# Turning the q/k tiles on the TensorE instead of with DMA transposes, in the first phase of a hybrid attention layer

## The chip, the cores and the metric

The kernel runs on one core of a Trainium2 chip. The metric is device time in microseconds (us) of the whole program. Engines are named as in the profile: PE (TensorE matmul; PEld its weight load), DVE (VectorE), ACT (ScalarE), POOL (GpSimd), and SP (SyncE), which issues DMAs here.

## The reference

One encoder layer for 2048 tokens of width 1024. The input is RMS-normalised and multiplied with one combined weight `w_in` (1024 x 2464). The result is split into eight parts:

```python
proj = einsum('bsd,dn->bsn', rms_norm(h, norm_in), w_in)
a_q, a_k, a_v, a_g, b_cq, b_ckv, b_kr, b_g = split(proj, ...)   # 512 128 128 512 384 256 32 512
q, k = rope(rms_norm(a_q)), rope(rms_norm(a_k))                 # 8 and 2 heads of 64
qb = rms_norm(b_cq) @ w_uq                                      # 4 heads of 96
kvb = rms_norm(b_ckv) @ w_ukv                                   # 4 heads of 64 + 128
qb, kb = per-head rms_norm, rope on the last 32 channels        # kb: 64 of kvb and 32 of b_kr
y = concat(attention(q, k, v) * silu(a_g), attention(qb, kb, vb) * silu(b_g))
out = h + y @ w_out
```

So per token there are 1408 columns of q and k after norm and rotation: 640 of group A (8 q heads and 2 k heads of 64) and 768 of group B (4 q heads and 4 k heads of 96).

## The kernel before

Every float32 factor is split into a high and a low float16 part, and a product is made of three float16 products (high·high, high·low, low·high).

There are three phases, one after the other. Phase 1 makes q, k, v and the gates, 16 tiles of 128 tokens; phase 2 is the attention; phase 3 gates, multiplies with `w_out` and adds the input. Only phase 1 changes. Its loop runs over 8 pairs of tiles (h = 0, 1); the first and last pair are written out, the other six are a hardware loop. Each engine has its own in-order program, and semaphores join them. The order of a tile on each engine sets everything that follows:

- PE, tile t: `cq`, `ckv`, `aq`, `akv` (products of xT with column blocks of `w_in`, 24 matmuls each), the transposes of the latents (10), `ag`, then `uq`, `ukv0`, `ukv1` from the transposed latents, the transposes of the next tile's x (16, L659), and `bg`. All products go through a ring of three PSUM banks, so a product waits for the evacuation three products back.
- ACT, tile t: `x_hi(t+1)` (square, sqrt, and after the DVE's reciprocal the high half of x), `z_hi(t-1)` (the high half of the 1408 finished q/k columns, L392 and L393), the evacuations of `cq` and `ckv`, the latent norm (L426 to L437), the evacuations of `aq`, `akv`, `ag`, `uq`, `ukv0`, `ukv1`, the square of all 1408 columns (`sq`, L461), the high half of v, two square roots, and the evacuation of `bg`.
- DVE, tile t: the reciprocal for x, `z_lo(t-1)` (L514, L515), `x_lo(t+1)` (L502), the latents' low half (L542, L544), the copies of transposed latents and x (L547, L549, L508), and then the long chain on R, the 1408 columns: sums of `sq`, the norm factors, gains and rotation (L559 to L609). `z_hi(t)` can start when it is over.
- SP, tile t: loads of the rotation table and x, then `turn_z(t-1)`: two DMA transposes, `zh` and `zl`, into `zT`, chunks of 128 columns. A group B head has 96 columns, so it is put into a slot of 128, with 32 zero columns. Then, for h = 0, `store_z` of the pair before (14 DMAs out of `zT`), and the stores of v and of the gate.

After the last tile, z has to be split, turned and stored, and the last gate stored, before phase 2 starts.

Of the kernel before, what the change touches and what calls it, by code (L numbers as in the profile page):

```python
# [19 lines left out]
F16 = mybir.dt.float16  # L20
ALU = mybir.AluOpType
ACT = mybir.ActivationFunctionType
AX = mybir.AxisListType.X

P = 128
# [4 lines left out]
HB, NOPE, ROPE, DVB = 4, 64, 32, 128  # L30
DB = NOPE + ROPE
# [10 lines left out]
CAK, CBQ, CBK, NZ = 512, 640, 1024, 1408  # L42


NCH = 5 + 2 * HB
NZP = NCH * P

ONE = 64.0

# [30 lines left out]
def phase1(nc, early, x, w_in, w_uq, w_ukv, g_in, g_cq, g_ckv, g_heads, trig, eye, QA, QBd, KBd, VA, VB, G):  # L80
    with ExitStack() as ctx:
# [12 lines left out]
        gcq = sb("gcq", [P, 3])  # L94
        gckv = sb("gckv", [P, 2])
        gains = sb("gains", [P, NZ])
        ident = sb("ident", [P, P], F16)
        eps = sb("eps", [P, 1])
        xin = sb("xin", [P, 2, D])
# [3 lines left out]
        xh = sb("xh", [P, D], F16)  # L103
        xl = sb("xl", [P, D], F16)
        junk = sb("junk", [P, D])
        eye32 = junk[:, 0:P]
        xT = sb("xT", [P, 2, 2, KT, P], F16)
        cq32 = sb("cq32", [P, RQ])
        ckv32 = sb("ckv32", [P, RKV + ROPE])
# [16 lines left out]

        ring = [ps(f"ring{i}", [P, 512]) for i in range(3)]
        xtp = [ps(f"xtp{i}", [P, KT, P], F16) for i in range(2)]
        trp = [ps(f"trp{i}", [P, KT, P], F16) for i in range(2)]

        s_const = sem("const_loaded")
        s_gains = sem("gains_loaded")
# [22 lines left out]
        s_rc = sem("rope_chain")  # L155
        s_zh = sem("z_hi")
        s_zl = sem("z_lo")
        s_zth = sem("z_hi_turned")
        s_ztl = sem("z_lo_turned")
        s_zst = sem("zT_stored")  # L160
        s_v32 = sem("v_raw")
        s_vhi = sem("v_hi")
# [23 lines left out]

            return turn(t, name) % 3 if isinstance(t, int) else ORDER[name] % 3

        def latent_heads(z):

            return z[:, CBQ:].rearrange("p (h d) -> p h d", d=P)[:, :, 0:DB]

        def head_rows(r):

            return r[:, CBQ:].rearrange("p (h d) -> p h d", d=DB)

        xt = x.rearrange("b (t p) d -> (b t) p d", p=P)
        trt = trig.rearrange("(t p) c -> t p c", p=P)
# [47 lines left out]
        def _(sp):  # L246
            sp.dma_start(xin[:, 0, :], xt[0]).then_inc(s_x[0], 16)
            sp.dma_start(gin[:, :], g_in.rearrange("l (k p) -> (l p) k", p=P), allow_slow_non_contiguous=True).then_inc(s_const, 16)
            sp.dma_start(eye32, eye).then_inc(s_const, 16)
            sp.dma_start(gcq[:, :], g_cq.rearrange("l (k p) -> (l p) k", p=P), allow_slow_non_contiguous=True).then_inc(s_const, 16)  # L250
            sp.dma_start(gckv[:, :], g_ckv.rearrange("l (k p) -> (l p) k", p=P), allow_slow_non_contiguous=True).then_inc(s_const, 16)
            for n in range(len(pieces)):
# [14 lines left out]
            def tile(i, h, first, last):  # L267
                t = i * 2 + h
                if not (last and h == 1):

                    if not (first and h == 0):
                        sp.wait_ge(s_rc, t * RC)
                    sp.dma_start(trg[:, 1 - h, :], trt[t + 1]).then_inc(s_trig[1 - h], 16)
                if not last:

                    sp.wait_ge(s_dx, t * 2 + 2)
                    sp.dma_start(xin[:, h, :], xt[t + 2]).then_inc(s_x[h], 16)
                if t > 0:
                    turn_z(t - 1)
                if h == 0 and not first:  # L280

                    sp.wait_ge(s_zth, t * 16)
                    sp.wait_ge(s_ztl, t * 16)
                    store_z(i - 1)
                if last and h == 1:
                    store_g(T14)
                sp.wait_ge(s_vhi, t + 1)
                sp.wait_ge(s_vlo, t + 1)
                sp.dma_start(VA[t], va[:, :, :]).then_inc(s_vst, 16)
                sp.dma_start(VB[t], vb[:, :, :]).then_inc(s_vst, 16)  # L290
                if not last:
                    store_g(t)
                if first and h == 1:
                    sp.wait_ge(s_whi, rows_before[-1])
                    sp.wait_ge(s_wlo, rows_before[-1])

            def turn_z(t):

                h, pr = t % 2, t // 2
                cols = slice(P * h, P * h + P)  # L300
                if t == 0:
                    sp.wait_ge(s_ones, 4)
                elif h == 0:
                    sp.wait_ge(s_zst, pr * ZST)
                    sp.wait_ge(s_kst, pr * KST)
                sp.wait_ge(s_zh, t + 1)
                sp.dma_start_transpose(zT[:, 0:NCH, cols], zh[:, :]).then_inc(s_zth, 16)
                sp.wait_ge(s_zl, t + 1)
                sp.dma_start_transpose(zT[:, NCH:, cols], zl[:, :]).then_inc(s_ztl, 16)

            def store_g(t):

# [22 lines left out]
                    sp.dma_start(KBd[s].rearrange("h pr r t -> pr r h t")[pr],  # L335
                                 zT[0:DB, NCH * s + 9:NCH * s + 13, :]).then_inc(s_zst, 16)

            for t in range(TILES):
                tile(t // 2, t % 2, t < 2, t >= T14)
            sp.wait_ge(s_zst, (PAIRS - 1) * ZST)  # L340
            first_q()
            turn_z(T15)
            sp.wait_ge(s_zth, TILES * 16)
            sp.wait_ge(s_ztl, TILES * 16)
            store_z(PAIRS - 1)
            store_g(T15)
            sp.wait_ge(s_q0, 96)
# [6 lines left out]
        @block.gpsimd  # L354
        def _(pool):
            pool.memset(va[:, :, 2 * DA:2 * DA + 1], 1.0).then_inc(s_ones, 1)
            pool.memset(vb[:, :, 2 * DVB:2 * DVB + 1], 1.0).then_inc(s_ones, 1)
            for z in (zh, zl):
                pool.memset(z[:, CBQ:].rearrange("p (h d) -> p h d", d=P)[:, :, DB:], 0.0).then_inc(s_ones, 1)
            pool.wait_ge(s_whi, rows_before[-1])  # L360
            pool.wait_ge(s_wlo, rows_before[-1])
            for g in range(GA):
                pool.memset(early.ka_up[g][0:64, :], ONE)
                pool.memset(early.qa_ml[g][0:64, :], 0.0)

        @block.scalar
        def _(act):
# [20 lines left out]
            def z_hi(t, h):  # L388
                act.wait_ge(s_rc, t * RC + RC)
                if not zero(t):  # L390
                    act.wait_ge(s_zth, t * 16)
                act.activation(zh[:, 0:CBQ], R[:, h, 0:CBQ], ACT.Copy)  # L392
                act.activation(latent_heads(zh), head_rows(R[:, h, :]), ACT.Copy).then_inc(s_zh, 1)  # L393

            whole = lambda r: r

# [6 lines left out]
            def split_hi(n):  # L403

                raw, src, gain, hi, lo = pieces[n]
                for b in range(2):
                    act.wait_ge(s_w[slots[n]][b], turns[n] * 16 + 16)
                    for k in range(depth[n])[half(n, b)]:
                        act.activation(hi[:, k, :], raw[:, k, :], ACT.Copy, scale=gain[:, k:k + 1]).then_inc(s_whi, 1)

            def tile(i, h, first, last):
# [43 lines left out]
                         (kb[:, 2 * n:2 * n + 2, 0:NOPE], lambda r: heads(r)[:, :, 0:NOPE]))  # L455
                if new:
                    split_hi(7)
                act.wait_ge(s_ring, turn(t, "ukv1") + 1)
                if not (first and h == 0):
                    act.wait_ge(s_hsum, t * 2)  # L460
# [12 lines left out]
                    gate(t, "bg")  # L473

            act.wait_ge(s_const, 64)
            act.activation(ident[:, :], eye32, ACT.Copy).then_inc(s_ident, 1)
            act.wait_ge(s_ident, 1)
            act.wait_ge(s_eps, 1)
            x_hi(0, 0)
            for n in range(5):  # L480
# [1 line left out]
            loop(act, lambda i, first, last: [tile(i, h, first, last) for h in range(2)])  # L482
            gate(T15, "ag")
            z_hi(TILES - 1, 1)
            act.wait_ge(s_zth, TILES * 16)
            act.wait_ge(s_ztl, TILES * 16)
            keep_k(act, PAIRS - 1, s_klast)
            gate(T15, "bg")

# [1 line left out]
        def _(dve):  # L491
# [18 lines left out]
            def z_lo(t, h):  # L510
                dve.wait_ge(s_zh, t + 1)
                if not zero(t):
                    dve.wait_ge(s_ztl, t * 16)
                dve.tensor_tensor(zl[:, 0:CBQ], R[:, h, 0:CBQ], zh[:, 0:CBQ], ALU.subtract)  # L514
                dve.tensor_tensor(latent_heads(zl), head_rows(R[:, h, :]), latent_heads(zh), ALU.subtract).then_inc(s_zl, 1)  # L515

            def split_lo(n):

# [105 lines left out]
        def _(pe):  # L624
# [37 lines left out]
            def transpose_latents(t, new):  # L662
# [5 lines left out]
                for b, (c0, nk) in enumerate(((0, 3), (RQ, 2))):  # L668
# [2 lines left out]
                            last = pe.transpose(trp[b][:, s * nk + k, :], src[:, c0 + k * P:c0 + (k + 1) * P], ident[:, :])  # L671
                    last.then_inc(s_ltp, 1)

            def tile(i, h, first, last):
                t = i * 2 + h
                new = first and h == 0
                pe.wait_ge(s_xt, t * 2 + 2)
                proj_in(t, h, "cq", new)
                proj_in(t, h, "ckv", new)
                proj_in(t, h, "aq", new)  # L680
                proj_in(t, h, "akv", new)
                transpose_latents(t, new)
                if last and h == 1:
                    proj_in(T14, 0, "bg", False)
                else:
                    proj_in(t, h, "ag", new)
                pe.wait_ge(s_lt, t + 1)
                steps = [[(latT[:, k, :], uq_hi[:, k, :]), (latT[:, k, :], uq_lo[:, k, :]), (latT[:, 3 + k, :], uq_hi[:, k, :])]
                         for k in range(3)]
                project(t, "uq", 384, "uq", steps, new)  # L690
                for n in range(2):
                    cols = slice(384 * n, 384 * n + 384)
                    steps = [[(latT[:, 6 + k, :], ukv_hi[:, k, cols]), (latT[:, 6 + k, :], ukv_lo[:, k, cols]),
                              (latT[:, 8 + k, :], ukv_hi[:, k, cols])] for k in range(2)]
                    project(t, f"ukv{n}", 384, "ukv", steps, new)
                if not (last and h == 1):
                    transpose_x(t + 1, 1 - h)
                if not last:
                    proj_in(t, h, "bg", new)

            pe.wait_ge(s_ident, 1)
            transpose_x(0, 0)
            loop(pe, lambda i, first, last: [tile(i, h, first, last) for h in range(2)])
            proj_in(T15, 1, "ag", False)
            proj_in(T15, 1, "bg", False)


# [699 lines left out]
```

## Time and profile before

| | |
|---|---|
| Time, median of 3 runs | 1674.78 us (1674.67 to 1677.39) |
| The profiled execution's own time | 1674.67 us |
| Its span, first to last instruction | 1672.5 us |
| PE busy, share of the span | 94% |
| DVE, ACT, POOL busy | 71%, 65%, 34% |
| Mean granted clock of PE | 0.979 of full speed |
| Phase 1 | up to 532.0 us |

A busy share is an average over three phases; the change lies in the first 532 us, so what matters is which engine sets the pace there, and what waits at its end.

### The profile page before, as it was taken

What the parts mean: (1) busy time and instruction counts of PE and PEld (TensorE: products, weight loads), DVE (VectorE), ACT (ScalarE), POOL (GpSimd) and SP (SyncE); (2) the same over time, 40 slices, a digit from 0 to 9 for tenths busy, and PEclk for the clock granted to TensorE, in tenths of its full rate; (3) what the DMA queues carried; (4) which work ended last, traced back from release to release, by engine and by line L of the source; (5) the groups of instructions that cost most, each with busy time, mean ns of one, the idle gap of its engine ahead of it and who ended that gap; (6) DMA issues with size and microseconds to landing.
All of it is one profiled execution on the core that took longest, in us unless ns stands there. A gap on an engine that the chain in (4) does not pass through costs nothing. (4 is left out here: it accounts for less than half of the span.)

```text
span 1672.5 us, 38256 instructions
## 1 busy us (share of the span) xinstructions
PE 1566.9 (94%) x13808; PEld 914.9 (55%) x13808; DVE 1181.3 (71%) x1664; ACT 1083.8 (65%) x1410; POOL 565.4 (34%) x478
## 2 busy tenths in 40 slices
PE   5899999999993799999999999999999999869998
PEld 2456555565551355665566556656665665534444
DVE  6665464654644889988998899889888988443322
ACT  8444444444431588888888888888888888643322
POOL 0100000000000356666666566656666665600000
PEclk9999999999996899999999999999999999979999
DMA  8343343353246422432243224322432243045563
GB/s 299 94 113 92 92 127 88 100 127 92 79 98 144 150 64 64 92 79 62 59 95 79 62 59 95 79 62 59 95 78 63 59 95 75 15 151 184 168 193 109
DMA packets 296351, 166.77 MB, mean 100 GB/s; under 512 B 118256, under 2 KB 279536, under 8 KB 296304
## 3 DMA queue, kind: packets, MB, share of 16 engines
q1 hardware_dynamic: 295824, 165.97, 38.2%
q8 instruction: 27, 0.44, 0.1%
q10 hardware_dynamic: 480, 0.20, 0.0%
q14 instruction: 20, 0.16, 0.0%
HBM read 109.85 MB, written 40.92 MB: 90 GB/s over the span
## 5 line engine op out<-in xcount | busy, mean ns | idle before, releaser
L940 POOL TENSOR_TENSOR p_pl<-p_p,p_ph 128x512 f16<-128x512 f32 x384 | 502.0, 1313 | 789.7 <-ACT p_ph L976 729.8
L991 DVE TENSOR_REDUCE p_part<-p_mx 128x2 f32<-128x1024 f32 x384 | 468.3, 1220 | 86.2 <-PE p_mx L1067 68.3
L967 ACT ACTIVATE p_p<-p_st 128x1024 f32<-128x1024 f32 x384 | 391.3, 1019 | 125.9 <-PE p_st L1099 68.1
L639 PE MATMUL p_ring<-p_w_hi,p_xT 128*128 128x512 f16 (+3 forms) x1536 | 389.2, 339 | 13.5 <-DVE p_w_lo L522 10.3
L976 ACT ACTIVATE p_ph<-p_p 128x1024 f16<-128x1024 f32 x336 | 355.3, 1057 | 18.3
L1019 DVE TENSOR_TENSOR p_pl<-p_p,p_ph 128x512 f16<-128x512 f32 x384 | 325.8, 849 | 10.3 <-ACT p_ph L976 9.4
L639 PE MATMUL p_ring<-p_w_lo,p_xT 128*128 128x512 f16 (+3 forms) x768 | 260.2, 339 | 0.0
L639 PEld LDWEIGHTS p_ring<-p_w_hi,p_xT 128*128 128x128 f16 x1536 | 151.1, 98 | 136.0 <-issue 12.9
L1131 PE MATMUL p_acc<-p_vas,p_ph 128*128 128x129 f16 x2048 | 207.9, 221 | 0.0
L1132 PE MATMUL p_acc<-p_vas,p_pl 128*128 128x65 f16 x2048 | 201.0, 193 | 0.0
L1131 PEld LDWEIGHTS p_acc<-p_vas,p_ph 128*128 128x128 f16 x2048 | 180.6, 97 | 36.4 <-issue 14.3
L1098 PE MATMUL p_st<-early 128*128 128x512 f16 x512 | 194.7, 380 | 0.0
L1099 PE MATMUL p_st<-early 128*128 128x512 f16 x512 | 194.6, 380 | 0.0
L1132 PEld LDWEIGHTS p_acc<-p_vas,p_pl 128*128 128x128 f16 x2048 | 181.4, 98 | 13.5
L1135 PE MATMUL p_acc<-p_vbs,p_ph 128*128 128x129 f16 x1024 | 185.9, 221 | 0.0
L1137 PE MATMUL p_acc<-p_vbs,p_pl 128*128 128x129 f16 x1024 | 184.6, 222 | 0.0
L1136 PE MATMUL p_acc<-p_vbs,p_ph 128*128 128x128 f16 x1024 | 184.2, 219 | 0.0
L1356 PE MATMUL p_po<-p_w_hi,p_yT 128*128 128x512 f16 x512 | 158.8, 383 | 8.7 <-ACT p_yT L1282 4.3
L1067 PE MATMUL p_mx<-early 64*128 64x512 f16 x512 | 104.4, 404 | 45.7 <-DVE p_kb L1041 24.5
L1135 PEld LDWEIGHTS p_acc<-p_vbs,p_ph 128*128 128x128 f16 x1024 | 100.9, 99 | 50.4 <-issue 39.9
L639 PEld LDWEIGHTS p_ring<-p_w_lo,p_xT 128*128 128x128 f16 x768 | 75.5, 98 | 53.6 <-issue 0.5
L508 DVE COPY p_xT<-p_xtp 128x1024 f16<-128x1024 f16 x32 | 20.7, 686 | 117.8 <-PE p_xtp L659 117.8
(130 smaller groups left out, 2027.4 us busy)
## 6 DMA issues: line engine op xcount, KB each, us to landing
p_vbs<-scratch_vb SPq DMA_DIRECT2D x16, 1028.0 KB, 6.1
p_xin<-in_x SPq DMA_DIRECT2D x16, 512.0 KB, 3.8
scratch_g<-p_g SPq DMA_DIRECT2D x16, 512.0 KB, 2.6
p_kb<-scratch_kb SPq DMA_DIRECT2D x32, 256.0 KB, 5.3
p_gt<-scratch_g SPq DMA_DIRECT2D x16, 512.0 KB, 4.7
p_xr<-in_x SPq DMA_DIRECT2D x16, 512.0 KB, 4.1
out<-p_res SPq DMA_DIRECT2D x16, 512.0 KB, 3.0
early<-in_w_in SPq DMA_DIRECT2D x6, 1024.0 KB, 7.0
```

The source lines that it names most:

```text
L639: last = pe.matmul(ring_t[:, 0:w], a, b, start=(k == 0 and m == 0), stop=(k == len(steps) - 1 and m == len(terms) - 1))
L940: pool.tensor_tensor(pl[:, s % NP, 1, :], p32[:, s % N32, QB:], ph[:, s % NP, 1, :], ALU.subtract).then_inc(s_lop, 1)
L967: act.activation(p32[:, s % N32, :], st[:, s % 2, :, :].rearrange("p a b -> p (a b)"), ACT.Exp, scale=scale).then_inc(s_exp, 1)
L976: act.activation(ph[:, s % NP, :, :].rearrange("p a b -> p (a b)"), p32[:, s % N32, :], ACT.Copy).then_inc(s_hi, 1)
L991: dve.tensor_reduce(part[:, e // MPAIRS % 3, 2 * c:2 * c + 2], mx[:, :, :], AX, ALU.max).then_inc(s_red, 1)
L1019: dve.tensor_tensor(pl[:, s % NP, 0, :], p32[:, s % N32, 0:QB], ph[:, s % NP, 0, :], ALU.subtract).then_inc(s_lo, 1)
L1098: pe.matmul(out, ka_hl[g][:, keys], qa_hh[g][:, :], start=True, stop=False)
L1099: end = pe.matmul(out, ka_up[g][:, keys], qa_ml[g][:, :], start=False, stop=True)
L1131: pe.matmul(a, hi, vas[:, t, g, :], start=new, stop=False, skip_group_check=True)
L1132: last = pe.matmul(a[:, DA:], lo, vas[:, t, g, DA:], start=False, stop=end, skip_group_check=True)
L1135: pe.matmul(a, hi, vbs[:, t, DVB:], start=new, stop=False, skip_group_check=True)
L1137: last = pe.matmul(a, lo, vbs[:, t, DVB:], start=False, stop=end, skip_group_check=True)
```

## The change

The two DMA transposes per tile go. In their place PE transposes the 26 chunks (13 of `zh`, 13 of `zl`) against the identity into PSUM, in four groups, one bank each, and ACT copies each group to `zT`. A third PSUM bank is taken for it (`trp` 2 to 3, which makes 8 banks used). The chunks of group B heads start every 96 columns in the unpadded `zh`/`zl` (each reads 128 columns, of which 96 are used), so `z_hi` and `z_lo` become one operation of 1408 columns each, instead of two. The eye gets a tensor of its own.

Where the new work stands in the order: on PE, in tile t, groups 0 to 2 of tile t-1 come between `ukv1` and the transposes of x, group 3 after these, ahead of `bg`. On ACT the four copies come after the evacuation of `ukv1` and ahead of `sq`. At the end the last tile's 26 transposes stand between `ag` and `bg`.

```diff
-NCH = 5 + 2 * HB
-NZP = NCH * P
+CHUNKS = [128 * c for c in range(5)] + [CBQ + DB * c for c in range(8)]
+NZP = CHUNKS[-1] + P
+NCH = len(CHUNKS)
...
+        eye32 = sb("eye32", [P, P])
-        eye32 = junk[:, 0:P]
-        trp = [ps(f"trp{i}", [P, KT, P], F16) for i in range(2)]
+        trp = [ps(f"trp{i}", [P, KT, P], F16) for i in range(3)]
+        ZG = [(0, 7), (7, 13), (13, 20), (20, 26)]
...
 SP
-                if t > 0:
-                    turn_z(t - 1)
                 if h == 0 and not first:
-                    sp.wait_ge(s_zth, t * 16)
-                    sp.wait_ge(s_ztl, t * 16)
+                    sp.wait_ge(s_zt, t * 4)
                     store_z(i - 1)
...
-                sp.dma_start_transpose(zT[:, 0:NCH, cols], zh[:, :]).then_inc(s_zth, 16)
-                sp.dma_start_transpose(zT[:, NCH:, cols], zl[:, :]).then_inc(s_ztl, 16)
...
-            for t in range(TILES):
-                tile(t // 2, t % 2, t < 2, t >= T14)
+            loop(sp, lambda i, first, last: [tile(i, h, first, last) for h in range(2)])
...
 ACT
-                act.activation(zh[:, 0:CBQ], R[:, h, 0:CBQ], ACT.Copy)
-                act.activation(latent_heads(zh), head_rows(R[:, h, :]), ACT.Copy).then_inc(s_zh, 1)
+                act.activation(zh[:, 0:NZ], R[:, h, :], ACT.Copy).then_inc(s_zh, 1)
+            def z_evac(t, h, pair):
+                for n, (a, b) in enumerate(ZG):
+                    act.wait_ge(s_zp, t * 4 + n + 1)
+                    if n == 0 and h == 0 and pair is not None:
+                        act.wait_ge(s_zst, pair * ZST)
+                        act.wait_ge(s_kst, pair * KST)
+                    act.activation(zT[:, a:b, P * h:P * h + P], trp[n % 3][:, 0:b - a, :], ACT.Copy).then_inc(s_zt, 1)
...
                 if new:
                     split_hi(7)
+                else:
+                    z_evac(t - 1, 1 - h, i if h == 1 and not first else None)
                 act.wait_ge(s_ring, turn(t, "ukv1") + 1)
...
             gate(T15, "ag")
             z_hi(TILES - 1, 1)
-            act.wait_ge(s_zth, TILES * 16)
-            act.wait_ge(s_ztl, TILES * 16)
+            z_evac(TILES - 1, 1, None)
+            act.wait_ge(s_zt, TILES * 4)
             keep_k(act, PAIRS - 1, s_klast)
             gate(T15, "bg")
 DVE
-                dve.tensor_tensor(zl[:, 0:CBQ], R[:, h, 0:CBQ], zh[:, 0:CBQ], ALU.subtract)
-                dve.tensor_tensor(latent_heads(zl), head_rows(R[:, h, :]), latent_heads(zh), ALU.subtract).then_inc(s_zl, 1)
+                dve.tensor_tensor(zl[:, 0:NZ], R[:, h, :], zh[:, 0:NZ], ALU.subtract).then_inc(s_zl, 1)
 PE
+            def transpose_z(t, after, groups):
+                if groups[0] == 0:
+                    pe.wait_ge(s_zh, t + 1)
+                    if after is not None:
+                        pe.wait_ge(s_lt, after)
+                for n in groups:
+                    a, b = ZG[n]
+                    if n == 2:
+                        pe.wait_ge(s_zl, t + 1)
+                    if n == 3:
+                        pe.wait_ge(s_zt, t * 4 + 1)
+                    for j in range(a, b):
+                        c0 = CHUNKS[j % NCH]
+                        src = zh if j < NCH else zl
+                        last = pe.transpose(trp[n % 3][:, j - a, :], src[:, c0:c0 + P], ident[:, :])
+                    last.then_inc(s_zp, 1)
...
                 proj_in(t, h, "aq", new)
+                if not new:
+                    if not (first and h == 1):
+                        pe.wait_ge(s_zt, t * 4 - 4)
                 proj_in(t, h, "akv", new)
...
+                if not new:
+                    transpose_z(t - 1, t + 1, (0, 1, 2))
                 if not (last and h == 1):
                     transpose_x(t + 1, 1 - h)
+                if not new:
+                    transpose_z(t - 1, t + 1, (3,))
                 if not last:
                     proj_in(t, h, "bg", new)
...
             proj_in(T15, 1, "ag", False)
+            transpose_z(TILES - 1, None, (0, 1, 2, 3))
             proj_in(T15, 1, "bg", False)
```

Left out: GpSimd clears 32 columns of `zh` and `zl` at the start where it cleared four slots of 32, and PE waits for that once.

## Rows read from the trace of the kernel before

**Rows 1.** The page's slices, each 1/40 of the span: PE busy in tenths.

```profile
PE   5899999999993799999999999999999999869998
```

**Rows 2.** Busy time by stretch, one steady tile: window, length, engines, PEclk, DMA share, GB/s.

```profile
204.48:234.36 29.88, 29.88 (x193) 17.60 (x191) 16.50 (x32) 13.53 (x32) 0.00 (x0) 1.00 0.45 108
```

**Rows 3.** Line L659, transposes of x's high half, 60 to 520 us: min/median/max ns, first to last start.

```profile
L659 PE MATMUL p_xtp<-p_ident,p_xh x112: 219/219/219, 85.0 to 473.8; 128*128 128x128 f16 x112
```

**Rows 4.** Timeline of PE, a steady tile: start, length, engine, line, operation, tensors, shapes, count.

```profile
234.36 0.61 PE L659 MATMUL p_xtp<-p_ident,p_xh 128*128 128x128 f16 x8
...
235.25 0.38 PE L639 MATMUL p_ring<-p_w_hi,p_xT 128*128 128x512 f16 x1
...
254.97 0.27 PE L639 MATMUL p_ring<-p_w_hi,p_xT 128*128 128x256 f16 x1
255.11 0.33 PE L671 MATMUL p_trp<-p_ident,p_lat_hi 128*128 128x128 f16 x3
```

**Rows 5.** Timeline of ACT, the same tile and the start of the next.

```profile
234.84 0.27 ACT L385 ACTIVATE p_R<-p_ring 128x128 f32<-128x128 f32 x1
235.15 1.38 ACT L461 ACTIVATE p_sq<-p_R 128x1408 f32<-128x1408 f32 x1
...
248.37 0.72 ACT L392 ACTIVATE p_zh<-p_R 128x640 f16<-128x640 f32 x1
248.99 0.83 ACT L393 ACTIVATE p_zh<-p_R 128x768 f16<-128x768 f32 x1
249.73 0.47 ACT L385 ACTIVATE p_cq<-p_ring 128x384 f32<-128x384 f32 x1
250.10 0.40 ACT L385 ACTIVATE p_ckv<-p_ring 128x288 f32<-128x288 f32 x1
```

**Rows 6.** Timeline of DVE, the same stretch.

```profile
241.76 1.63 DVE L587 TENSOR_TENSOR p_R<-p_R,p_gains 128x1408 f32<-128x1408 f32 x1
...
249.95 0.82 DVE L514 TENSOR_TENSOR p_zl<-p_R,p_zh 128x640 f16<-128x640 f32 x1 [2.67 <-ACT p_zh L393]
250.69 0.95 DVE L515 TENSOR_TENSOR p_zl<-p_R,p_zh 128x768 f16<-128x768 f32 x1
...
254.53 0.48 DVE L544 SCALAR_TENSOR_TENSOR p_lat_lo<-p_ckv,p_lstat,p_lat_hi 128x256 f16<-128x256 f32 x1
```

**Rows 7.** Timeline of ACT in phase 3: float16 copies out of PSUM.

```profile
1503.93 1.92 ACT L1282 ACTIVATE p_yT<-p_tp 128x1024 f16<-128x1024 f16 x2
```

**Rows 8.** Timeline of all engines, last tile of phase 1 and the phase's end.

```profile
492.35 0.33 PE L671 MATMUL p_trp<-p_ident,p_lat_hi 128*128 128x128 f16 x3 [1.48 <-issue]
...
501.50 0.38 PE L639 MATMUL p_ring<-p_w_hi,p_xT 128*128 128x512 f16 x1
...
502.29 1.38 ACT L461 ACTIVATE p_sq<-p_R 128x1408 f32<-128x1408 f32 x1
...
511.64 0.38 PE L639 MATMUL p_ring<-p_w_hi,p_xT 128*128 128x512 f16 x1
...
514.28 0.74 ACT L392 ACTIVATE p_zh<-p_R 128x640 f16<-128x640 f32 x1 [6.74 <-DVE p_R L609]
...
515.77 1.32 SPq L307 DMA_TRANSPOSE p_zT<-p_zh  x1
...
521.74 1.50 SPq L331 DMA_DIRECT2D scratch_qa<-p_zT  x2
...
527.67 0.53 SPq L314 DMA_DIRECT2D scratch_g<-p_g  x1
```

**Rows 9.** Waits of SP's queue, 100 to 535 us: total us, times, longest.

```profile
SPq L352 <- DMA scratch_g<-p_g: 3.2, 1, 3.2
```

**Rows 10.** Busy time by stretch, as rows 2: around PE's pause between the phases.

```profile
514.00:516.00 2.00, 0.00 (x0) 0.00 (x0) 0.47 (x2) 1.47 (x2) 0.00 (x0) 0.89 0.00 0
...
555.00:556.00 1.00, 0.03 (x2) 0.03 (x2) 0.92 (x1) 0.00 (x0) 0.00 (x0) 0.50 0.57 70
...
559.00:560.00 1.00, 1.00 (x3) 0.32 (x3) 1.00 (x1) 0.97 (x2) 0.00 (x0) 0.52 1.03 426
```

More of the change, by code:

```diff
@@ L157, in phase1 @@
         s_zl = sem("z_lo")
-        s_zth = sem("z_hi_turned")
-        s_ztl = sem("z_lo_turned")
+        s_zp = sem("zT_in_psum")
+        s_zt = sem("zT_in_sbuf")
         s_zst = sem("zT_stored")
@@ L187, in bank @@
             return turn(t, name) % 3 if isinstance(t, int) else ORDER[name] % 3
[L189 to L195, printed above, removed]
+        ZG = [(0, 7), (7, 13), (13, 20), (20, 26)]
         xt = x.rearrange("b (t p) d -> (b t) p d", p=P)
@@ L248, in _ @@
             sp.dma_start(gin[:, :], g_in.rearrange("l (k p) -> (l p) k", p=P), allow_slow_non_contiguous=True).then_inc(s_const, 16)
-            sp.dma_start(eye32, eye).then_inc(s_const, 16)
+            sp.dma_start(eye32[:, :], eye).then_inc(s_const, 16)
             sp.dma_start(gcq[:, :], g_cq.rearrange("l (k p) -> (l p) k", p=P), allow_slow_non_contiguous=True).then_inc(s_const, 16)
@@ L295, in tile @@
                     sp.wait_ge(s_wlo, rows_before[-1])
[L297 to L306, printed above, removed]
-                sp.dma_start_transpose(zT[:, 0:NCH, cols], zh[:, :]).then_inc(s_zth, 16)
-                sp.wait_ge(s_zl, t + 1)
-                sp.dma_start_transpose(zT[:, NCH:, cols], zl[:, :]).then_inc(s_ztl, 16)
             def store_g(t):
@@ L336, in store_z @@
                                  zT[0:DB, NCH * s + 9:NCH * s + 13, :]).then_inc(s_zst, 16)
-            for t in range(TILES):
-                tile(t // 2, t % 2, t < 2, t >= T14)
+            loop(sp, lambda i, first, last: [tile(i, h, first, last) for h in range(2)])
             sp.wait_ge(s_zst, (PAIRS - 1) * ZST)
             first_q()
-            turn_z(T15)
-            sp.wait_ge(s_zth, TILES * 16)
-            sp.wait_ge(s_ztl, TILES * 16)
+            sp.wait_ge(s_zt, TILES * 4)
             store_z(PAIRS - 1)
@@ L357, in _ @@
             pool.memset(vb[:, :, 2 * DVB:2 * DVB + 1], 1.0).then_inc(s_ones, 1)
-            for z in (zh, zl):
-                pool.memset(z[:, CBQ:].rearrange("p (h d) -> p h d", d=P)[:, :, DB:], 0.0).then_inc(s_ones, 1)
+            pool.memset(zh[:, NZ:], 0.0).then_inc(s_ones, 1)
+            pool.memset(zl[:, NZ:], 0.0).then_inc(s_ones, 1)
             pool.wait_ge(s_whi, rows_before[-1])
@@ L390, in z_hi @@
                 if not zero(t):
-                    act.wait_ge(s_zth, t * 16)
-                act.activation(zh[:, 0:CBQ], R[:, h, 0:CBQ], ACT.Copy)
-                act.activation(latent_heads(zh), head_rows(R[:, h, :]), ACT.Copy).then_inc(s_zh, 1)
+                    act.wait_ge(s_zp, t * 4)
+                act.activation(zh[:, 0:NZ], R[:, h, :], ACT.Copy).then_inc(s_zh, 1)
[6 more added lines that the diff above has]
+                    act.activation(zT[:, a:b, P * h:P * h + P], trp[n % 3][:, 0:b - a, :], ACT.Copy).then_inc(s_zt, 1)
             whole = lambda r: r
@@ L475, in _ @@
             act.wait_ge(s_const, 64)
-            act.activation(ident[:, :], eye32, ACT.Copy).then_inc(s_ident, 1)
-            act.wait_ge(s_ident, 1)
+            act.activation(ident[:, :], eye32[:, :], ACT.Copy).then_inc(s_ident, 1)
             act.wait_ge(s_eps, 1)
@@ L512, in z_lo @@
                 if not zero(t):
-                    dve.wait_ge(s_ztl, t * 16)
-                dve.tensor_tensor(zl[:, 0:CBQ], R[:, h, 0:CBQ], zh[:, 0:CBQ], ALU.subtract)
-                dve.tensor_tensor(latent_heads(zl), head_rows(R[:, h, :]), latent_heads(zh), ALU.subtract).then_inc(s_zl, 1)
+                    dve.wait_ge(s_zp, t * 4)
+                dve.tensor_tensor(zl[:, 0:NZ], R[:, h, :], zh[:, 0:NZ], ALU.subtract).then_inc(s_zl, 1)
             def split_lo(n):
@@ L701, in _ @@
             pe.wait_ge(s_ident, 1)
+            pe.wait_ge(s_ones, 4)
             transpose_x(0, 0)
```

## The prediction

> **What bounds the kernel now.** I read the page's slices first, then a steady tile of phase 1 as one stretch, then the three engines' timelines of that tile, and last the phase's end. The slices show PE busy at 9 tenths through phase 1, with a hole only near 532 us, where the phases meet [rows 1]. A steady tile takes 29.88 us, and PE is busy in all of it at full clock, while DVE works 16.5 us and ACT 13.5 us [rows 2]. So whatever is put on PE in a tile is paid in full, and an engine with half its time free looks harmless. But each engine works in order, so the second thing to read is how late ACT and DVE deliver. I count from T, the moment when PE leaves `ukv1` for the transposes of x: 234.36 [rows 4].
>
> From T a chain runs through both engines: the evacuation of `ukv1`, `sq` on ACT at 235.15, the R chain on DVE, x_hi, z_hi at 248.37, the evacuation of `cq` at 249.73 [rows 5], z_lo at 249.95, x_lo, the latents' norm, and their low half, which ends at 254.53 + 0.48 = 255.01 [rows 6], T + 20.65. PE transposes the latents at 255.11; its last matmul before started at 254.97 and takes 0.11 of issue (256 columns at 2.4 GHz), so it was free at 255.08 [rows 4]. The chain arrives 0.07 us ahead of PE. There is no slack in it: the tile is bound by PE and by this chain at once. That is the reading on which the forecast rests.
>
> **The change part by part.**
>
> PE's new work: 26 transposes a tile. The 16 of x go from 234.36 to 235.25, 0.0556 us each, though one is shown 0.219 long [rows 3, 4]; they are pipelined. 26 x 0.0556 = 1.45 us a tile, at full clock.
>
> The Trainium skill (TensorE: Matmul & The Clock Gate, Part 4) gives about 275 ns for a 128x128 transpose in one kernel's context, and says that the full clock doesn't engage for them; by it the 26 would take 7.15 us. The rows above show 56 ns from one to the next, and PEclk 1.00 over the tile.
>
> ACT's new work: two copies of 896 columns and two of 768, PSUM to SBUF, float16. The nearest row is the same kind of copy with 1024 columns in phase 3: two in 1.92 [rows 7]. ACT takes 0.86 ns a column (`sq`, 1408 columns, 1.38; z_hi's first part, 640, 0.72 [rows 5]), and the next operation starts 0.10 before the last one's end even with a wait between (cq at 249.73 for 0.47, ckv at 250.10 [rows 5]). One of 1024 is then 1.01; 896 give 0.90 and 768 give 0.80, together 3.40, less 4 x 0.10 = 3.0 us. From below, no overlap lost and a shorter write would give 2.8; from above, no overlap and 0.1 for each wait gives 3.8. I take 3.0.
>
> Are the groups ready in time? Group 0 is issued at T + 0.39 and readable about 0.2 later, just as ACT comes free at 235.0 (the R part of `ukv1` starts at 234.84 and hands on 0.17 later). Groups 1 and 2 are out by T + 1.1, ahead of their copies. Group 3 follows the transposes of x, at T + 2.0, and needs the copy of group 0, done at T + 1.6; its own copy is due at T + 3.0. So ACT is never short of work: `sq` moves from 235.15 to 235.0 + 3.0 = 238.0, by 2.85 us.
>
> What is late next: everything behind `sq`. The sums wait for it, R for the sums, x_hi, z_hi, cq, z_lo and the latents follow in order, and nothing in between waits for anything slower (`bg`, x's square and its root are done before R is). So the latents come 2.85 us later, less two small gains: z_hi as one operation takes 1.38, as `sq` does, and one hand-over less, instead of 1.45 (248.37 to 249.82 [rows 5]), z_lo takes 1.63, as the other 1408-column operation, instead of 1.69 (249.95 to 251.64 [rows 6]). Chain: +2.85 - 0.15 = +2.7. PE arrives only 1.45 later. It must wait 2.7 - 1.45 - 0.07 = 1.2 us ahead of the latents' transposes, and a tile lasts 29.88 + 2.63 = 32.5 us. The ring wait of `akv` for `cq`'s evacuation stays covered: it ends at 250.20 + 2.75 = 252.95 against PE's arrival at 252.56 + 1.45 = 254.0.
>
> How many: the transposes of x start at 85.0 in tile 1 and at 473.4 in tile 14 (the last of its eight at 473.8 [rows 3]), 13 periods of 29.88. 13 x 2.63 = 34.2. From tile 14 to 15 PE skips `bg` and already waits for the latents (1.48 idle [rows 8]), so that interval takes the whole +2.7.
>
> The end, counted from the last T, 501.50 [rows 8]. Before: sq at +0.79, zh starts at +12.78, the DMA transposes start at +14.27, and zT is there at +20.24. After: zh starts at 12.78 + 2.85 = 15.6 and ends at 17.0, zl ends at 18.65. PE has been idle since about +7, and before, the grant fell to the lower level within 4 us after PE's last work at 512.0 [rows 8, 10], so I price the transposes at 0.11: group 0 out at 18.0, copied by 18.9, group 1 by 19.6, group 2 (19.5, readable at 19.7) by 20.6, group 3 by 21.3. zT is ready 1.05 later than before. SP's eight stores take 521.74 to 527.67 = 5.93, and the gate's store comes then, at 27.2. But the gate needs `bg`, and `bg` now stands behind the 26 transposes: it starts at +20.1, not right behind `ag`. In phase 2 dense work from 556.0 on was granted full clock at about 560 [rows 10]; with 4 us at the lower level 9 of its matmuls take 3.9 and the other 15 take 3.2, its end is at 27.6, evacuated (0.6) by 28.2. The gate's store moves from +26.17 to +28.2, and the phase ends with it (SP waits 3.2 for it [rows 9]): +2.0. Bounds: +1.05 (SP's queue alone) and +5.3 (all of `bg` at the lower level).
>
> Costed at nothing: the removed DMA transposes (PE and the chain never wait for them in the loop; two issues less on SP). The 14 z stores move behind the copies, to T + 3.9; at 5.93 / 8 = 0.74 each they hold SP's queue for some 10 us, and v's store and the gate's behind them go out by T + 15, where their buffers are wanted again more than 10 us later, in the next tile. Were this cover gone, each us beyond it would be paid in every second tile. The wait for 32 zero columns, the eye's own tensor, SP's hardware loop: none on the path.
>
> Sum, against the profiled 1674.67: 34.2 + 2.7 + 2.0 = 38.9, so 1713.6. The profiled run is 0.1 below the median, which changes nothing.
>
> **Rivals.**
>
> - No stall, PE's work alone: the chain has slack that I don't see, or ACT's copies run beside the PE transposes enough. Then 13 x 1.45 + 2.7 + 2.0 = 23.6, 1698.3. For it: ACT is idle for half the tile. Against it: the 0.07 us at 255.0.
> - Heavier copies: ACT doesn't overlap them, or writing blocks of 128 with gaps costs more: 3.4 to 3.8 instead of 3.0, 14 x 0.4 to 0.8 more, 1719 to 1725. Against it: the cq/ckv row.
> - Transposes that don't overlap, 0.219 each as their own length says: groups 0 to 2 take 4.4, x another 0.9, group 3 another 1.3, its copy ends at 7.4 and `sq` moves by 6.6: 14 x 6.45 + 4 = 94, 1769. The clock gate page's figure lies beyond this length. Against it: the 16 of x in 0.89.
> - Not slower: the loop hides all of it and the end decides, where PE and ACT turn z in 21.3 - 17.0 = 4.3 us, against 521.74 - 515.75 = 6.0 before [rows 8], if `bg` too is ready in time. That gains 1.7, 1672.9. It decides from the point where the loop costs less than 1.7 / 13 = 0.13 us a tile, so both PE's 1.45 and the chain's 2.7 would have to be covered. Against it: PE is 100% busy at PEclk 1.00 over the tile [rows 2], so there is no idle time to put 1.45 us into.
>
> **How the numbers follow.** Forecast 0.74, no stall 0.11, heavier copies 0.10, unpipelined transposes 0.02, not slower 0.03. The range goes from just below the no-stall case to the upper end of the heavier copies, 1696 to 1725; my own case with the bounds of its copies (2.8 to 3.4) and of the end is 1710 to 1722. A difference of 0.2% (3.3 us) is about what can be told from no change. Slower: all but the last case, 0.97; same 0.02, faster 0.01.
>
> **What would show it.** In the profile after: a tile period of 32.5 us; PE's waits, none in the loop before, a group of some 1.2 us x 13 ahead of the latents' transposes (L671 before), released by the latents; x transposes at T + 1.1, four ACT copies of 0.9 and 0.8, `sq` 3.6 us after T instead of 0.8; PE at the lower clock from its first z transposes of the last tile into `bg`; phase 2 starting at about 571. A period near 31.3 without waits would make the no-stall rival right; copies much over 1 us, or transposes more than 0.06 apart, the others. I am wrong too if phases 2 and 3, with unchanged code, change their length.

## The result, and the profile after

| | before | after |
|---|---|---|
| Time, median | 1675.99 us (1674.67 to 1677.39, 4 runs) | 1713.39 us (1712.44 to 1714.27, 4 runs) |
| Ratio, with its 95% interval | | 1.0224 (1.0209 to 1.0239) |
| Profiled execution: its time, its span | 1674.67, 1672.5 us | 1717.09, 1715.3 us |

The kernel is 37.4 us slower; forecast were +38.9 us, 1713.6. The profiled execution of after lies 3.7 above its median and that of before 1.3 under its own, so the two traces differ by more than the medians, by 42.8 us of span. Where that lies, read from the starts of the same instructions in both (T is the moment when PE leaves `ukv1`):

| piece | before | after | difference | forecast |
|---|---|---|---|---|
| up to T of tile 1 | 84.98 | 86.65 | +1.7 | 0 |
| 13 periods, tiles 1 to 14 | 388.41 (29.88 each) | 423.91 (32.61 each) | +35.5 | +34.2 |
| T of tile 14 to T of tile 15 | 28.11 | 30.90 | +2.8 | +2.7 |
| from there to phase 2 | 30.53 | 31.84 | +1.3 | +2.0 |
| phase 2 | 931.3 | 930.0 | -1.3 | 0 |
| phase 3 | 209.2 | 212.0 | +2.8 | 0 |

PE is as busy as before through phase 1, in tenths, which is why the slices are no place to look for the cause (compare [rows 1]):

```profile
PE   5899999999997499999999999999999999969998
```

One steady tile as a stretch, from T to T (columns as [rows 2]):

```profile
217.03:249.65 32.62, 31.48 (x219) 18.97 (x218) 16.44 (x31) 16.34 (x35) 0.00 (x0) 1.00 0.13 45
```

It lasts 32.62 us where [rows 2] had 29.88; PE has 26 instructions more and is now idle for 1.14 us of it; ACT works 2.8 us more. The clock is full. The stores of z fall into every second tile, so the DMA share has to be read over two tiles: it fell from 0.41 to 0.24, and the tile became no shorter for it.

The waits of PE, 100 to 500 us, all of them (total, times, longest); before, PE waited for nothing from T of tile 1 to T of tile 14:

```profile
PE p_trp L654 <- issue: 13.6, 12, 1.1
```

The timeline of PE in the next tile: the new transposes (L673) around those of x (L642), and the latents' transposes (L654) with the wait ahead of them.

```profile
249.65 0.89 PE L673 MATMUL p_trp<-p_ident,p_zh 128*128 128x128 f16 x13
250.37 0.55 PE L673 MATMUL p_trp<-p_ident,p_zl 128*128 128x128 f16 x7
250.76 0.61 PE L642 MATMUL p_xtp<-p_ident,p_xh 128*128 128x128 f16 x8
...
251.66 0.50 PE L673 MATMUL p_trp<-p_ident,p_zl 128*128 128x128 f16 x6
...
273.11 0.33 PE L654 MATMUL p_trp<-p_ident,p_lat_hi 128*128 128x128 f16 x3 [1.14 <-issue]
```

From 249.65 to 250.76 there are 20 transposes, 0.056 us each, as those of x [rows 4]. ACT in the same tile, then DVE (answering to [rows 5] and [rows 6]):

```profile
250.13 0.27 ACT L360 ACTIVATE p_R<-p_ring 128x128 f32<-128x128 f32 x1
250.28 3.14 ACT L376 ACTIVATE p_zT<-p_trp 128x896 f16<-128x896 f16 x4
253.26 1.42 ACT L446 ACTIVATE p_sq<-p_R 128x1408 f32<-128x1408 f32 x1
...
266.53 1.36 ACT L367 ACTIVATE p_zh<-p_R 128x1408 f16<-128x1408 f32 x1
267.79 0.47 ACT L360 ACTIVATE p_cq<-p_ring 128x384 f32<-128x384 f32 x1
```

```profile
268.01 1.63 DVE L498 TENSOR_TENSOR p_zl<-p_R,p_zh 128x1408 f16<-128x1408 f32 x1 [2.58 <-ACT p_zh L367]
...
272.53 0.48 DVE L527 SCALAR_TENSOR_TENSOR p_lat_lo<-p_ckv,p_lstat,p_lat_hi 128x256 f16<-128x256 f32 x1
```

`sq` starts 3.61 us after T (before: 0.79), the high half of z 16.9 (14.0), the latents' low half ends 23.4 (20.65). The whole chain is shifted by the copies, and PE takes up the latents 0.1 us after they end.

The last tile and the end of the phase, all engines (answering to [rows 8]; T is 541.46):

```profile
541.46 0.89 PE L673 MATMUL p_trp<-p_ident,p_zh 128*128 128x128 f16 x13
...
557.11 1.38 ACT L367 ACTIVATE p_zh<-p_R 128x1408 f16<-128x1408 f32 x1 [7.66 <-DVE p_R L592]
...
558.55 1.57 PE L673 MATMUL p_trp<-p_ident,p_zh 128*128 128x128 f16 x13 [9.78 <-ACT p_zh L367]
559.51 3.28 ACT L376 ACTIVATE p_zT<-p_trp 128x896 f16<-128x896 f16 x4 [1.02 <-PE p_trp L673]
...
562.81 1.53 SPq L309 DMA_DIRECT2D scratch_qa<-p_zT  x2
...
568.38 0.60 ACT L360 ACTIVATE p_g<-p_ring 128x512 f32<-128x512 f32 x1 [5.59 <-PE p_ring L622]
569.00 0.35 SPq L292 DMA_DIRECT2D scratch_g<-p_g  x1
```

z is turned and copied in 562.81 - 557.11 = 5.7 us from the start of its split, against 521.74 - 514.28 = 7.5 before [rows 8]; but it starts 2.9 us later after T, and the last gate is ready only at 568.98.

### The profile page after: what moved, and what is told of

Same layout as the page of the kernel before. It is cut to its first block and busy times, and to the rows that moved or that the text cites. A ratio compares the mean times of both kernels' runs of the same rounds, so it can differ in the third digit from the quotient of the medians.

```text
span 1715.3 us, 39468 instructions
## 1 busy us (share of the span) xinstructions
PE 1598.0 (93%) x14224; PEld 939.9 (55%) x14224; DVE 1179.4 (69%) x1648; ACT 1128.7 (66%) x1458; POOL 565.4 (33%) x478
## 5 line engine op out<-in xcount | busy, mean ns | idle before, releaser
L622 PEld LDWEIGHTS p_ring<-p_w_hi,p_xT 128*128 128x128 f16 x1536 | 151.6, 99 | 138.7 <-issue 18.5
```

The lines of the kernel that those rows point to most:

```text
L622: last = pe.matmul(ring_t[:, 0:w], a, b, start=(k == 0 and m == 0), stop=(k == len(steps) - 1 and m == len(terms) - 1))
```

## The experiments

They ran in two groups, each beside the kernel before on a chip of its own. In the first group (PE's part alone, ACT's part alone, the same work late, the last tile turned on PE) its median was 1677.35 (15 runs), in the second (both parts, the small delay, two copies early and two late, the tuned end) 1676.29 (9 runs). Each difference below is to the median of its own group.

**PE's part alone.** The kernel before, with 26 transposes of the identity per tile into a spare bank that nobody reads:

```diff
+                if not new:
+                    turn_extra(20)
                 if not (last and h == 1):
                     transpose_x(t + 1, 1 - h)
+                if not new:
+                    turn_extra(6)
```

> The kernel before, DMA transposes kept, with 26 more PE transposes of the identity per tile (20 after ukv1, 6 after the transposes of x) into a spare bank that nobody reads. My theory: PE's work alone costs 26 x 0.056 = 1.45 us a tile and no wait, since the chain of ACT and DVE moves only by the later transposes of x (0.9 us): a period of 31.3 us, PE without waits in the loop, 13 x 1.45 + 0.9 = +19.8 us, about 1695.8 against 1676. Rival (the transposes are dear, 0.219 each): +70 us or more. Rival (PE's added work is all that the change cost): close to the change's +37.

Measured: 1697.17 us, +19.8, ratio 1.0114 (1.0097 to 1.0132). PE's timeline, two tiles: no wait ahead of the latents, 31.31 from one to the next.

```profile
235.10 0.33 PE L672 MATMUL p_trp<-p_ident,p_lat_hi 128*128 128x128 f16 x3
...
244.25 1.28 PE L677 MATMUL p_extra<-p_ident 128*128 128x128 f16 x20
...
266.41 0.33 PE L672 MATMUL p_trp<-p_ident,p_lat_hi 128*128 128x128 f16 x3
```

So PE's work costs 1.43 us a tile, a little more than half of what the change cost.

**ACT's part alone.** The kernel before, with four copies of an unchanging PSUM bank ahead of `sq`:

```diff
+                else:
+                    for n, c in enumerate((7, 6, 7, 6)):
+                        act.activation(dump[:, 0:c, n % 2, :], extra[:, 0:c, :], ACT.Copy)
                 act.wait_ge(s_ring, turn(t, "ukv1") + 1)
```

Left out of this cut: semaphores with which ACT waits for the bank once, and for its own copies where it writes a place again.

> The kernel before, with four ACT copies (896, 768, 896, 768 columns, float16, PSUM to SBUF) of an unchanging bank between the evacuation of ukv1 and sq, and no PE transposes in the loop. My theory: sq moves by 2.8 us, the latents with it, PE waits for them 2.75 us a tile although it has no more work than before; period 32.6 us, as in the changed kernel, and the end is late by 2.8 too: 13 x 2.75 + 2.8 + 2.8 = +41 us, about 1717, no less than the whole change. Rival (the costs of PE and ACT add up, so ACT's part is the change less PE's part): +18, 1694. Rival (ACT is idle for half the tile and hides it): 1676.

Measured: 1736.21 us, +58.9, ratio 1.0355 (1.0338 to 1.0373). The direction was right and the size was not: 18 us more than my theory said, and 21 more than the whole change costs. ACT's timeline: `sq` starts 3.61 us after T (257.21), 2.82 later than before, as forecast.

```profile
257.85 3.14 ACT L469 ACTIVATE p_junk<-p_extra 128x896 f16<-128x896 f16 x4
260.82 1.42 ACT L473 ACTIVATE p_sq<-p_R 128x1408 f32<-128x1408 f32 x1
```

PE's timeline, two tiles, and the clock after the first of them (columns as [rows 10]):

```profile
241.53 0.28 PE L651 MATMUL p_ring<-p_w_hi,p_xT 128*128 128x256 f16 x1 [0.40 <-ACT p_cq L388]
246.40 0.37 PE L683 MATMUL p_trp<-p_ident,p_lat_hi 128*128 128x128 f16 x3 [2.07 <-issue]
...
280.83 0.33 PE L683 MATMUL p_trp<-p_ident,p_lat_hi 128*128 128x128 f16 x3 [2.06 <-issue]
```

```profile
246.00:247.00 1.00, 0.60 (x8) 0.64 (x9) 0.29 (x1) 0.06 (x1) 0.00 (x0) 0.77 0.43 81
247.00:248.00 1.00, 1.00 (x7) 0.61 (x6) 0.88 (x2) 0.00 (x0) 0.00 (x0) 0.50 0.00 0
248.00:249.00 1.00, 1.00 (x3) 0.30 (x2) 0.01 (x1) 0.00 (x0) 0.00 (x0) 0.50 0.25 55
249.00:250.00 1.00, 1.00 (x4) 0.44 (x3) 0.00 (x0) 0.00 (x0) 0.00 (x0) 0.52 0.20 43
250.00:251.00 1.00, 1.00 (x7) 0.41 (x6) 0.00 (x0) 0.00 (x0) 0.00 (x0) 1.00 0.29 65
```

PE waits nearly as my theory has it (0.4 to 0.5 + 2.07 us a tile, forecast 2.75), and the period would be 32.7. But right behind this wait the granted clock is at the lower level (1.2 GHz) for some 3.4 us, and the matmuls in it take twice as long: 1.7 us lost. Of the 13 periods 3 lasted 32.7 us and 10 lasted 34.4; 10 x 1.7 = 17 us, nearly all that was missing. The second price of a wait is the clock. Whether it was the wait that brought it down, or the copies, the next experiment tells.

**Both parts together**, in the kernel before:

> The two single additions together in the kernel before: the four dummy ACT copies ahead of sq, and 26 transposes of the identity per tile on PE, DMA transposes kept. My theory: the transposes fall into PE's wait for the latents, which shrinks from 2.5 to about 1.3 us a tile, and with so short a wait the clock is not lowered in the loop; period 32.7 us in every tile, total 13 x 2.75 + 2.8 + 2.8 = +41 us, about 1718, some 17 us faster than the copies alone (1736) although it does more. Rival (the costs add up, or the fall of the clock comes from the copies and not from PE's wait): 1736 or more.

Measured: 1718.71 us, +42.4, ratio 1.0259 (1.0243 to 1.0275). It does more than the copies alone and costs 16.5 us less (42.4 against 58.9). PE's timeline, two tiles, 32.76 apart; the periods are 32.67 and 32.77 by turns:

```profile
241.29 0.33 PE L683 MATMUL p_trp<-p_ident,p_lat_hi 128*128 128x128 f16 x3 [1.20 <-issue]
...
274.05 0.33 PE L683 MATMUL p_trp<-p_ident,p_lat_hi 128*128 128x128 f16 x3 [1.29 <-issue]
```

The transposes fill the wait, and behind a wait of 1.2 to 1.3 us the clock stayed up in every tile. The same copies ran here, so it was the longer waits and not they that went with the fall. The DMA transposes were still in this kernel: its loop period, 32.72 on average, is 0.1 above that of the changed kernel, and the prediction put 0.15 on z's two merged operations, which this kernel doesn't have. So nothing, or at most 0.1 us a tile, is left for the removed transfers.

**A small delay.** Only one of the four copies ahead of `sq`:

> The kernel before with only one dummy ACT copy of 896 columns ahead of sq. My theory (the chain has 0.07 us of slack, everything beyond it is paid): sq 0.66 us later, period 30.47 us, PE waits 0.6 us a tile for the latents, clock not lowered; 13 x 0.6 + 0.7 + 0.7 = +9 us, about 1686. Rival (a small delay is absorbed somewhere in half-idle ACT and DVE): 1677.

Measured: 1686.93 us, +10.6, ratio 1.0057 (1.0042 to 1.0073). PE's timeline, two tiles, 30.56 apart, then ACT's, T at 241.09:

```profile
231.94 0.33 PE L683 MATMUL p_trp<-p_ident,p_lat_hi 128*128 128x128 f16 x3 [0.44 <-issue]
...
262.50 0.33 PE L683 MATMUL p_trp<-p_ident,p_lat_hi 128*128 128x128 f16 x3 [0.53 <-issue]
```

```profile
242.53 1.39 ACT L473 ACTIVATE p_sq<-p_R 128x1408 f32<-128x1408 f32 x1
```

`sq` starts 1.44 us after T, 0.65 later than before, on an engine that is idle for half the tile, and the period grows from 29.88 to 30.51, by 0.63. The chain has next to no slack, as [rows 4] and [rows 6] said.

**The same work, late.** The changed kernel with its copies moved behind the square roots of the head norms and the last group behind the evacuation of `bg`; on PE the six transposes of the last group move behind `bg` too (not in the cut below):

```diff
-                else:
-                    z_evac(t - 1, 1 - h, i if h == 1 and not first else None)
 ...
+                if not new:
+                    z_evac(t - 1, 1 - h, i if h == 1 and not first else None, (0, 1, 2))
                 if not last:
                     gate(t, "bg")
+                if not new:
+                    z_evac(t - 1, 1 - h, None, (3,))
```

> The changed kernel with the same transposes and the same copies, moved: ACT copies groups 0 to 2 after the square roots of the head norms and group 3 after the evacuation of bg; on PE group 3 stands after bg. My theory: sq is back at T + 0.8, PE no longer waits for the latents, and only PE's 1.45 us a tile are left: period 31.3 us, 13 x 1.45 + 0.75, less 1.3 at the end because z is turned quicker there: +18 us, about 1694, 19 us faster than the changed kernel. Rival (the wait before the latents is something else than sq's delay): 1713, period 32.6.

Measured: 1692.88 us, +15.5, ratio 1.0093 (1.0078 to 1.0108). It is some 21 us faster than the change with every instruction of it kept (20.5 by the medians, 37.4 - 15.5 = 21.9 by the distances to the kernel before). ACT's timeline, T at 243.11, and PE's, 31.32 apart:

```profile
243.90 1.38 ACT L445 ACTIVATE p_sq<-p_R 128x1408 f32<-128x1408 f32 x1
...
248.19 2.40 ACT L377 ACTIVATE p_zT<-p_trp 128x896 f16<-128x896 f16 x3
```

```profile
233.96 0.33 PE L657 MATMUL p_trp<-p_ident,p_lat_hi 128*128 128x128 f16 x3
...
265.28 0.33 PE L657 MATMUL p_trp<-p_ident,p_lat_hi 128*128 128x128 f16 x3
```

**Two copies early, two late:**

```diff
+                    z_evac(t - 1, 1 - h, i if h == 1 and not first else None, (0, 1))   # ahead of sq
 ...
+                    z_evac(t - 1, 1 - h, None, (2, 3))                                  # behind the square roots
```

> The changed kernel with the copies of groups 0 and 1 left ahead of sq and those of groups 2 and 3 behind the square roots of the head norms. My theory: sq is 1.4 us late, the latents 1.25, which is less than PE's own 1.45 + 0.07, so PE doesn't wait in the loop and the period is 31.3 us as with all copies late; between tiles 14 and 15 and at the end the 1.25 and 1.4 show: 13 x 1.45 + 1.25 - 0.35 = +19.7 us, about 1697, some 3 to 4 us above all copies late (1693) and 17 below the change. Rival (each copy ahead of sq costs its length): half way between, about 1703.

Here nothing moves on PE, only ACT's last two copies. Measured: 1694.94 us, +18.7, ratio 1.0113 (1.0098 to 1.0129), without a wait in the loop. PE's timeline, 31.32 apart, then ACT's, T at 241.42:

```profile
232.26 0.33 PE L657 MATMUL p_trp<-p_ident,p_lat_hi 128*128 128x128 f16 x3
...
263.58 0.33 PE L657 MATMUL p_trp<-p_ident,p_lat_hi 128*128 128x128 f16 x3
```

```profile
243.54 1.40 ACT L447 ACTIVATE p_sq<-p_R 128x1408 f32<-128x1408 f32 x1
```

`sq` starts 2.12 us after T, 1.33 later than before, and the period is that of PE's part alone (31.32): two copies ahead of `sq` are free as long as PE has 1.45 us of new work in the same tile. What costs is the larger of the two delays, not their sum.

**The end of the phase.** In the kernel before, only the last tile is turned on PE (after `bg`, into four banks that are free by then), and the last gate is stored first:

```diff
             gate(T15, "ag")
+            gate(T15, "bg")
             z_hi(TILES - 1, 1)
 ...
             proj_in(T15, 1, "bg", False)
+            pe.wait_ge(s_zh, TILES)
+            for n, (a, b, bk) in enumerate(ZG):    # 26 transposes, then ACT copies 3 groups, DVE 1
```

> The kernel before, DMA transposes kept for tiles 0 to 14; only the last tile's z is turned by PE (after bg, into the four banks free by then) and copied by ACT (3 groups) and DVE (1 group), and the last gate is stored ahead of the z stores. My theory: zT of the last tile is ready 1.8 us earlier (18.4 instead of 20.2 us after the last T), and the phase ends with a z store instead of the gate's: 3.0 us earlier, about 1673 against 1676. Rival (something else holds the phase's end, so nothing moves): 1676.

Measured: 1675.2 us, -2.2, ratio 0.9986 (0.9977 to 0.9995). From the last T to phase 2 it took 531.67 - 504.23 = 27.4 us, against 30.5 before. zT is ready 18.5 us after T instead of 20.2, which is 1.7 of the 3.1 gained; the rest goes with the new order of the stores, in which the gate's is no longer the last.

Then PE was kept busy up to the last z by 64 transposes of the identity, and one store was moved to ACT's queue:

```diff
             proj_in(T15, 1, "bg", False)
+            for j in range(64):
+                pe.transpose(extra[:, j % KT, :], ident[:, :], ident[:, :])
             pe.wait_ge(s_zh, TILES)
```

> The kernel with PE turning the last tile only, and two more changes at the end of the phase: 64 transposes of the identity keep PE busy between bg and the last z, so that its 26 transposes run at the full clock, and one z store goes from SP's queue to ACT's. My theory: zT 0.8 us earlier, the last store issued 0.6 us earlier on top, the phase's end 1.4 us earlier than with the last tile on PE alone: 26.0 us after the last T against 27.4, and 30.5 in the kernel before; about 4.5 us faster than before, 1673 against 1677.4. Rival (the end waits for the landing of the stores, not for their issue): 27 us after the last T, 1674.

Measured: 1670.7 us, -5.6, ratio 0.9964 (0.995 to 0.9977): 0.4% faster than the kernel before. From the last T to phase 2 it took 530.47 - 504.24 = 26.2 us, forecast 26.0 (its rival 27); zT is ready 0.7 us earlier than without the two additions, and what the moved store gave wasn't run by itself. Its end:

```profile
514.60 3.74 PE L727 MATMUL p_extra<-p_ident 128*128 128x128 f16 x64
...
518.55 0.90 PE L734 MATMUL p_trp<-p_ident,p_zh 128*128 128x128 f16 x13 [0.21 <-ACT p_zh L401]
519.52 1.62 ACT L499 ACTIVATE p_zT<-p_trp 128x896 f16<-128x896 f16 x2 [1.02 <-PE p_trp L734]
...
522.11 1.26 SPq L339 DMA_DIRECT2D scratch_qa<-p_zT  x2
...
530.47 0.32 SPq L880 DMA_DIRECT2D p_kb_m<-scratch_kb  x1
```

The stretch 516 to 518 us of this kernel, and then of the one without the 64 transposes (columns as [rows 10]):

```profile
516.00:518.00 2.00, 2.00 (x39) 2.00 (x37) 0.99 (x2) 0.98 (x2) 0.00 (x0) 1.00 0.68 270
```

```profile
516.00:518.00 2.00, 0.00 (x0) 0.00 (x0) 0.98 (x2) 0.99 (x2) 0.00 (x0) 0.84 0.64 262
```

With PE busy the 13 high chunks take 0.90 us; without, the same 13 took 1.57.

## Why the prediction was right, and where it was not

**What bounds the kernel: right.** PE and a chain through ACT and DVE bound the tile at once. Each of the two was loaded alone and each made it slower at once, by 1.43 us a tile for 1.45 of PE work and by 0.63 for a `sq` that is 0.65 late. The rival of the hidden loop is out with that.

**PE's 1.45 us: right.** 26 transposes add 1.60 to PE's busy time of a tile (31.48 against 29.88), 1.43 as measured alone. The rival of transposes at 0.219 is out. The Trainium skill (TensorE: Matmul & The Clock Gate, Part 4) has some 275 ns for one in a kernel's context. Here one is shown 219 ns long [rows 3] and they follow each other in 56 ns; for what a stream of them costs, the 56 decides.

**ACT's 3.0 us and the 2.85 of `sq`: right.** The copies took 3.14 for four, and `sq` moved by 2.82. Heavier copies are out.

**The wait of 1.2 us: right, and a little short.** It is 1.14, once a tile, in the place that was named, and the period is 32.61 against 32.5. Late copies take it away, also where nothing else moved (two early, two late), so it is the place of the copies and not their work. This also rejects the rival of the missing stall, which had +23.6: where there is no wait, the kernel is 15.5 to 18.7 us above the one before, and not 37.4. The 0.1 us by which the period was under-priced, 1.3 over 13 tiles, has two parts. The chain moved by 2.77 on average, not 2.70. And the slack was less than the 0.07 of the prediction, which set the end of the latents' low half (255.01) against the moment when PE was free (255.08) and left out the hand-over: wherever PE waits, it starts 0.10 after that half ends, and in [rows 4] it starts at 255.11, just this 0.10 later. In every second tile of the kernel before it is 0.10, in the others 0.16, so the slack was 0 and 0.06 us by turns.

**The end, +2.0: the term was mis-sized, it measured +1.3.** zT was ready 562.81 - 541.46 = 21.35 after T, forecast 21.3. The gate's store came at 27.5, not 28.2. I priced 9 matmuls of `bg` at the lower clock; 7 ran so, since the grant rose at about 564.4. These two are 0.43 of the 0.7; most of the rest is in the 0.4 that my sum has between the issue of the last matmul and the end of `bg`, where the trace has 0.2. SP's own queue was then nearly the limit, with its last z store issued at 568.57 and the gate's at 569.0.

**Costed at nothing: missed at one place.** The 1.7 us up to T of tile 1 are no part of any step. After a wait of 1.98 us in tile 1, which the kernel before has too (2.05), the clock fell in this execution for 3.4 us. In the ten profiled executions the distance from that wait to T is either 9.15 us (the kernel before, the ACT copies alone, two and two) or 10.83 (the other seven, among them the two that differ from the kernel before only at the end of the phase). So it isn't of the change; whether the kernel before has it too in other executions, its one profile can't show. Phases 2 and 3 are what the prediction named as a sign of being wrong, and they did change their length. But over the ten profiled executions, with the same code, phase 2 takes 930.0 to 932.1 us and phase 3 208.7 to 212.1; so their -1.3 and +2.8 can't be put down to the change. Without these and the 1.7, the change's own pieces sum to 35.5 + 2.8 + 1.3 = 39.6, against 38.9 forecast. That this is so close is in part luck: the loop was priced 1.3 too low and the end 0.7 too high. And the medians differ by only 37.4; where the other 2.2 are, one profile of each kernel can't tell.

**What I had not seen** is the price of a wait in clock, in my own expectation of the ACT copies alone. A chain of argument that stops at "PE waits 2.5 us" is short by 1.7 in 10 of 13 tiles. In the changed kernel it didn't matter, since PE's new work left only 1.14 to wait.

Left open: why the clock fell in 10 of 13 tiles with the same waits and not in the other 3, and what makes phase 3 vary.

## What to carry to other kernels

Before adding work to an engine with half its time free, look how closely the bounding engine follows what that engine delivers: here the margin was under 0.07 us, and of 3 us of copies ahead of the wrong instruction 2.7 were paid, while behind it they were free. Where two paths bind together, the loop pays the larger delay and not the sum, so work may be added to both up to the same amount. A transfer that nobody waits for gives nothing back when it is removed; replace it where somebody waits for it, here at the end of the phase, where that did gain.

## What the runs showed of the hardware

- A wait of PE in the loop of 2.07 us, with another of 0.4 to 0.5 some 5 us earlier, was followed in 10 of 13 tiles by 3.4 us at the lower clock; waits of 1.14 to 1.3 us, once a tile, never were. In tile 1 a wait of 1.98 to 2.05 us, with one of 1.4 to 1.5 some 5 us earlier, was followed by it in 7 of the 10 profiled executions.
- The clock stayed up under transposes alone: in the tuned end PE did nothing else from 514.6 to 518.3, and the grant stayed at 1.00, where without them its mean was 0.84 in 516 to 518. It also rose behind them: with the copies late, PE came back from 7.42 us of idle at 536.64 with 26 transposes, its first other matmul was at 539.66, and the grant rose in the stretch below (columns as [rows 10]). In the changed kernel, though, it rose only 5.9 us after the first of the same 26, at 564.4. The Trainium skill (TensorE: Matmul & The Clock Gate, Part 4) says that the full clock doesn't engage for transposes; the first two of these stretches don't agree.

```profile
540.00:541.00 1.00, 1.00 (x5) 0.44 (x4) 0.00 (x0) 0.88 (x2) 0.00 (x0) 0.89 0.00 0
```

- ACT copies float16 from PSUM at the pace of its float32 work: four copies, 3328 columns in all, into blocks of 128 with gaps, took 3.14 us. With the copies late, one of 768 columns took 0.81 by itself, where `z_hi` takes 0.83 for 768 of float32 [rows 5].
- PE took up the latents 0.10 us after DVE's last operation on them ended, in every tile of the loop in which it had waited.
